# Output projection of a hybrid decoder layer: seven products of f16 halves in place of fp32r rows, one weight scale

## The diff under test

The output projection is done per quarter of 512 output columns on 2 x 2 blocks: `mixed` is cut in two groups of input channels and two groups of prompt tokens, the quarter of `w_o` in two groups of input channels and two of 256 columns (B11, B12, B21, B22). Seven products (P1 to P7) of block sums replace eight block products for the prompt; GpSimd forms the sums of weight blocks (T1 to T4), VectorE those of token blocks, and VectorE recombines the products into the output rows. Every operand is scaled and split into f16 halves, three matmuls per pair. The sample tokens are multiplied by the four blocks directly. In the last quarter one token tile of each pair is done first and the other after it, from operands that are kept. The branch weights share one scale, from a pass over both that runs in the convolution stage, and `w_o` has one scale, from a pass over it during the branches; the norms block by block fall away there. The diff, cut to its core:

```diff
+FIRST_ORDER = ("B11", "B12", "T3", "T1", "T2", "B21", "B22", "T4")
+LATER_ORDER = ("B11", "B12", "T1", "T2", "B21", "B22", "T3", "T4")
+PRODUCT = dict(B11="P1", B21="P2", T1="P5", B22="P3", T2="P6", T3="P7", T4="P4")
...
+                if 0 <= n - EARLY_FROM - 1 < KC:
+                    load_early(n - EARLY_FROM - 1)
...
             for n in range(N_BR, N_WO):
-                split_scaled(n, 1.0, a_back)
-            for n in range(N_WO, N_END - 2):
-                split_lo(n, n % 2)
...
+                split_low(n)
+
+            for q in range(WP):
+                raw_q = wo_raw[q % 2]
+
+                def sum_of(name, h, first, second):
+                    c = slice(h * WK // 2, (h + 1) * WK // 2)
+                    a, b, out = [raw_q[SLOT[x]][:, c, :] for x in (first, second, name)]
+                    nc.gpsimd.tensor_tensor(out, a, b, ALU.subtract).then_inc(op_sum, 1)
...
+                for h in range(2):
+                    pool.wait_ge(op_lo, half_of(q, "T1", h) + 1)
+                    sum_of("T2", h, "B22", "T1")
...
+            def square_early(j):
+                act.wait_ge(early_here[j % 2], 16 + 32 * (j // 2 + 1))
+                nc.scalar.activation(squares[:, :], early_w[:, j % 2, :], ACT.Square, accum_out=early_sq[:, j:j + 1]
+                                     ).then_inc(early_squared, 1)
...
+            def mix_high(j):
+
+                act.wait_ge(mix_ready, j + 1)
+                two = slice(A_TWO, A_TWO + 2 * P) if j < WK else slice(A_TWO, A_TWO + 4 * P)
+                tokens = slice(0, 2 * P) if j < WK else slice(0, 4 * P)
+                nc.scalar.activation(tok[:, j, two], mix[:, j, tokens], ACT.Copy, scale=mix_scale)
...
+                act.wait_ge(mix_sums, j + 1)
...
+                nc.scalar.activation(tok[:, j - WK, 0:4 * P].rearrange("p (s t) -> p s t", s=2), sums_tmp[:, 0:2, :],
+                                     ACT.Copy, scale=mix_scale).then_inc(mix_hi, 1)
+                act.wait_ge(mix_lo, 2 * WK + 3 * (j - WK) + 1)
+                nc.scalar.activation(tok[:, j, 0:2 * P], sums_tmp[:, 2, :], ACT.Copy, scale=mix_scale
+                                     ).then_inc(mix_hi, 1)
...
+                for m in SQUARES_AT[j]:
+                    act.wait_ge(wo_here[0][m % 4], 16 + 16 * (m // 4 + 1))
...
+                    nc.scalar.activation(squares[:, :], wo_raw[0][m % 4][:, :, :].rearrange("p k c -> p (k c)"),
+                                         ACT.Square, accum_out=wo_sq[:, m:m + 1]).then_inc(wo_squared, 1)
...
+            def op_high(q, name, h):
...
+                    if o >= 4:
+                        act.wait_ge(op_used, o - 3)
+                    dst = half_ops[o % 4]
+                nc.scalar.activation(dst[:, 0, :, :], src, ACT.Copy, scale=wo_scale).then_inc(op_hi, 1)
...
+                    if q == 0 and at_op == 1:
+                        mix_high(KC - 1)
...
+            def op_low(q, name, h):
+
+                o = half_of(q, name, h)
+                op = kept_ops[name][h] if q == WP - 1 else half_ops[o % 4]
+                dve.wait_ge(op_hi, o + 1)
+                low_of(op[:, 1, :, :], wo_raw[q % 2][SLOT[name]][:, h * WK // 2:(h + 1) * WK // 2, :], wo_scale,
+                       op[:, 0, :, :]).then_inc(op_lo, 1)
...
+            def evict(q, name):
+                if name in ("B11", "B12"):
+                    return
+                dve.wait_ge(op_used, half_of(q, name, 1) + 1)
+                if name == "T1":
+                    add_product(q, "P5", 1, 1)
+                    add_product(q, "P5", 0, 1)
+                if name == "T2":
+                    make_u(q)
+                    for i, c in ((0, 1), (1, 0), (1, 1)):
+                        add_u(q, i, c)
+                if name == "B21":
+                    add_product(q, "P1", 0, 0)
+                    add_product(q, "P2", 0, 0)
+                if name == "B22":
+                    add_product(q, "P3", 0, 1)
+                    add_samples(q, 0)
+                    add_samples(q, 1)
+                if name == "T3":
+                    add_product(q, "P7", 1, 1)
+                    add_product(q, "P7", 1, 0)
+                if name == "T4":
+                    add_product(q, "P4", 1, 0)
...
+            for w in range(2, 8 * WP):
+                q, name = w // 8, pair_order(w // 8)[w % 8]
+                for h in range(2):
+                    op_low(q, name, h)
+                if w == 7:
+                    for before in range(6):
+                        evict_nth(before)
+                if w > 7:
+                    evict_nth(w - 2)
+            evict_nth(8 * WP - 2)
+            evict_nth(8 * WP - 1)
...
+                if t == 1:
+                    dve.wait_ge(row_out, 5)
+                    make_u(end, 1)
+                    add_u(end, 0, 1, 1)
+                    add_product(end, "P1", 0, 0, 1)
...
-            with pe.Fori(0, 3) as i:
-                for r in range(4):
-                    pe.wait_ge(mlo_ready, 2 * (4 * r + 4))
-                    rows_block(N_WO + r + i * 4, (N_WO + r) % 2, mhi, mlo, 4 * r, r == 0, r == 3, y_out,
-                               i * TILES if r == 0 else None, bank=Y_BANK)
...
+            def product(name, op, h, a, bank, first, last):
+
+                k0, hi, lo = tokens_of[name]
+                for c in range(WK // 2):
+                    k = k0 + h * WK // 2 + c
+                    for m, (x, b) in enumerate(((hi, 0), (lo, 0), (hi, 1))):
+                        ins = mm(ps[:, bank, a * WB:(a + 1) * WB], tok[:, k, x + a * P:x + (a + 1) * P], op[:, b, c, :],
+                                 start=(first and h == 0 and c == 0 and m == 0),
+                                 stop=(last and h == 1 and c == WK // 2 - 1 and m == 2))
+                return ins
...
+                    both = (ps[:, 6, cols], tok[:, k, A_SAMPLE:A_SAMPLE + 128], op[:, 0, c, :])
+                    high = (ps[0:64, 6, cols], tok[:, k, A_SAMPLE:A_SAMPLE + 64], op[:, 1, c, :])
...
+            pe.wait_ge(br_taken, KC - 1)
+            pe.wait_ge(mix_lo, 2 * WK)
+            for q in range(WP):
+                for name in pair_order(q):
+                    kind = PRODUCT.get(name)
+                    for h in range(2):
+                        op = kept_ops[name][h] if q == WP - 1 else half_ops[half_of(q, name, h) % 4]
+                        pe.wait_ge(op_lo, half_of(q, name, h) + 1)
+                        if q == 0 and name not in ("B11", "B12", "T3"):
+                            own = {"T1": 2, "T2": 2, "B22": 3}.get(name, 1)
+                            pe.wait_ge(mix_lo, 2 * WK + 3 * (3 + 4 * h) + own)
+                        if name in SLOTS:
+                            if q and name == "B11" and h == 0:
+                                pe.wait_ge(out_step, EVICTED[q - 1]["B22"])
+                            ins = sample_product(name, op, h)
...
+                            for a in range(2 if q < WP - 1 else 1):
+                                ins = product(name, op, h, a, BANKS[q][kind], a == 0, q == WP - 1 or a == 1)
+                        ins.then_inc(op_used, 1)
+
+            for name in ("B11", "T1", "T2", "B21", "B22", "T3", "T4"):
+                pe.wait_ge(out_step, EVICTED[WP - 1][FREED_BY[PRODUCT[name]]])
+                for h in range(2):
+                    ins = product(name, kept_ops[name][h], h, 1, BANKS[WP - 1][PRODUCT[name]], True, True)
+                ins.then_inc(row_out, 1)
```

More of the change, by code:

```diff
@@ L145, in landed_after @@
     total, out = [0, 0], []
-    for n in range(N_END):
-        total[n % 2] += 32 if N_BR <= n < N_WO else 16
+    for n in range(N_WO):
+        total[n % 2] += 32 if n >= N_BR else 16
         out.append(total[n % 2])
@@ L152, with pair_order, half_of, op_sum_at @@
 LANDED = landed_after()
+WP, WB, WK = 4, 256, 8
+SLOT = dict(B11=0, T1=0, T2=0, B12=1, T3=1, B21=2, T4=2, B22=3)
+SLOTS = ("B11", "B12", "B21", "B22")
+SUMS = ("T1", "T3", "T2", "T4")
+FIRST_ORDER = ("B11", "B12", "T3", "T1", "T2", "B21", "B22", "T4")
+LATER_ORDER = ("B11", "B12", "T1", "T2", "B21", "B22", "T3", "T4")
+PRODUCT = dict(B11="P1", B21="P2", T1="P5", B22="P3", T2="P6", T3="P7", T4="P4")
+EARLY_FROM = N_CU + 2
+SQUARED_BY = (0, 2, 4, 7, 10, 12, 14, 16, 16)
+SQUARES_AT = ((), (0, 1), (2,), (3,), (4,), (5, 6), (7,), (8, 9), (10,), (11,), (12,), (13,), (14,), (15,), (), ())
+MIX_DOWN = 2.0 ** -13
+ONE_BITS = 254 * 2.0 ** 23
+def pair_order(q):
+    return FIRST_ORDER if q == 0 else LATER_ORDER
+def half_of(q, name, h):
+    return 16 * q + 2 * pair_order(q).index(name) + h
+def op_sum_at(q, name, h=1):
+    return 8 * q + 2 * SUMS.index(name) + h + 1
+def quarter_landed(q):
+    return 16 * (q // 2 + 2 + (3 if q % 2 == 0 else 0))
+EVICTS = dict(B11=0, B12=0, T1=2, T2=4, B21=2, B22=5, T3=2, T4=1)
+FREED_BY = dict(P1="B21", P2="B21", P3="B22", P4="T4", P5="T1", P6="T2", P7="T3")
+def product_banks():
```

(86 more changed lines are left out.)

393 lines of the change are left out of this document (261 added, 132 removed).

## What the kernel has to compute

```python
def merge_and_norm(x, attn, za, c, zc, gt, ln_conv_g, ln_conv_b, w_att_out, w_conv_out, w_o, ln_post_g, ln_post_b):
    a_br = (attn * jax.nn.silu(za)) @ w_att_out
    c_br = (jax.nn.silu(layer_norm(c, ln_conv_g, ln_conv_b)) * jax.nn.silu(zc)) @ w_conv_out
    gate = jax.nn.sigmoid(gt.astype(jnp.float32)).astype(x.dtype)
    mixed = gate[..., 0, :] * a_br + gate[..., 1, :] * c_br
    return layer_norm(DEEPNORM_ALPHA * x + mixed @ w_o, ln_post_g, ln_post_b)
```

## The kernel as it stood

| what | value |
|---|---|
| time, median of 3 | 1504.43 us |
| profiled execution: span | 1502.7 us |
| TensorE matmul busy | 1489.3 us (99%) |
| ScalarE busy | 887.8 us (59%) |
| VectorE busy | 678.3 us (45%) |
| GpSimd busy | 668.7 us (44%) |
| chain that ended last | TensorE 97% |
| bytes moved | 174.11 MB, mean 116 GB/s |

### Profiler output for the unedited kernel

One profiled execution on the slowest core, in us unless ns is written; L12 is line 12 of the kernel. 1 busy time (PEld: TensorE's weight loads), 2 busy tenths in 40 slices (PEclk: granted clock), 3 DMA queues, 4 the chain that ended last, 5 costly groups with the idle time before them and its releaser, 6 DMA issues.

```text
span 1502.7 us, 28644 instructions
## 1 busy us (share of the span) xinstructions
PE 1489.3 (99%) x11036; PEld 1165.8 (78%) x11036; DVE 678.3 (45%) x1444; ACT 887.8 (59%) x1218; POOL 668.7 (44%) x665
## 2 busy tenths in 40 slices
PE   9999999999999999999999999999999999999997
PEld 9955677887777777777777777877777777888885
DVE  4244677762341010118888888594232222121028
ACT  5798756666665565665566666778876665221120
POOL 5344434433332443365555555775444444333350
PEclk9999999999999999999999999999999999999999
DMA  7334342333334555633333333334454444722213
GB/s 269 85 85 120 89 121 78 86 104 91 89 107 116 157 145 141 198 93 99 90 85 85 85 85 85 103 80 121 120 154 126 148 120 147 287 87 84 84 56 126
DMA packets 246595, 174.11 MB, mean 116 GB/s; under 512 B 10449, under 2 KB 222897, under 8 KB 245631
## 3 DMA queue, kind: packets, MB, share of 16 engines
q1 hardware_dynamic: 241319, 162.00, 37.3%
q10 hardware_dynamic: 5160, 10.48, 1.9%
HBM read 156.31 MB, written 16.87 MB: 115 GB/s over the span
## 4 chain that ended last, share of the span: by engine, by line
PE 97%; ACT 2%; DVE 0%; issue 0%; DVEq 0%; POOL 0%; ACTq 0%
PE ps L1837 61%; PE ps L2211 13%; PE ps L1808 12%; PE ps L1909 3%; PE ps L1975 1%; PE ps L2104 1%; PE ps L1805 1%; PE ps L1804 1%; PE ps L2094 1%; ACT x L1016 1%; PE ps L2063 1%; ACT whi L961 0%; ACT squares L943 0%; ACT scaled L960 0%; PE ps L2002 0%; PE ps L2012 0%
## 5 line engine op out<-in xcount | busy, mean ns | idle before, releaser
L1837 PE MATMUL ps<-x,whi 128*128 128x288 f16 (+2 forms) x4864 | 925.4, 290 | 0.0
L1837 PE MATMUL ps<-x,wlo 128*128 128x288 f16 (+2 forms) x2432 | 706.4, 290 | 0.0
L1837 PEld LDWEIGHTS ps<-x,whi 128*128 128x128 f16 x4864 | 471.5, 98 | 148.2 <-issue 8.4
L826 POOL TENSOR_TENSOR wlo<-scaled,whi 128x1024 f16<-128x1024 f32 x192 | 410.5, 2160 | 313.1 <-ACT whi L961 313.1
L1837 PEld LDWEIGHTS ps<-x,wlo 128*128 128x128 f16 x2432 | 237.9, 98 | 71.2
L960 ACT ACTIVATE scaled<-raw,few 128x1024 f32<-128x1024 f32 x192 | 219.5, 1143 | 16.4 <-ACT tmp_gate L1110 7.2
L961 ACT ACTIVATE whi<-raw,few 128x1024 f16<-128x1024 f32 x192 | 218.5, 1138 | 0.0
L950 ACT ACTIVATE few<-ps 128x1 f32<-128x1 f32 x96 | 16.3, 170 | 340.4 <-PE ps L1848 328.2
L2211 PE MATMUL ps<-b,whi 128*128 128x288 f16 x1024 | 188.5, 286 | 0.0
L943 ACT ACTIVATE squares<-raw 128x2048 bf16<-128x2048 f32 x95 | 180.3, 1898 | 0.0
L1635 DVE SCALAR_TENSOR_TENSOR ps<-U,dwT,ps 128x512 f32<-128x512 f32 x232 | 175.2, 755 | 0.0
(11 more groups left out here) (308 smaller groups left out, 1483.0 us busy)
## 6 DMA issues: line engine op xcount, KB each, us to landing
raw<-in_w_in_dram SPq DMA_DIRECT2D x82, 1024.0 KB, 5.7
raw<-in_w_o_dram SPq DMA_DIRECT2D x16, 1024.0 KB, 5.0
both_gates<-gates_dram SPq DMA_DIRECT2D x16, 576.0 KB, 6.8
raw<-in_w_att_out_dram SPq DMA_DIRECT2D x16, 512.0 KB, 4.1
raw<-in_w_conv_out_dram SPq DMA_DIRECT2D x16, 512.0 KB, 5.4
gates_dram<-tmp_gate ACTq DMA_DIRECT2D x24, 288.0 KB, 2.1
vpage<-in_cache_v_dram SPq DMA_DIRECT2D x32, 128.0 KB, 2.8
kTs<-in_cache_k_dram SPq DMA_DIRECT2D x64, 64.0 KB, 1.8
```

What stands on the lines that cost most here:

```text
L826: ins = nc.gpsimd.tensor_tensor(wlo16[:, buf, c], scaled[:, c], whi16[:, buf, c], ALU.subtract)
L1837: ins = mm(ps[:, bank + half, 0:width], w[b][:, k, :], x16[:, k, x, t0 + half * width:t0 + (half + 1) * width], start=(k == 0 and m == 0), ...
```

## Measured

Run time went up by 3.4%.

The time is 1555.66 us (median of 4 runs, 1553.77 to 1559.17) against 1504.39 us before: ratio 1.0344, 95% interval 1.033 to 1.0359. The change is slower by 51 us. The prediction was 1500 us, within 1490 to 1511.

What follows compares the result with a forecast made beforehand. TensorE was taken to set the time, with VectorE bounding the last quarter and end: 1289 + 128 + 12 + 32 + 37 + 3 = 1501, less about 2, plus 1.7, about 1500 us; range 1490 to 1511.

Steps and rivals of the forecast that it cites:

- the small losses: Branches and output stage: later weight split 4 us, third operand's wait 3, second quarter's first sample product 4; 12 in the sum.
- Only the column count matters: Output stage, TensorE: f16 costs no less per column than fp32r; 1600 matmuls of 256 columns at 0.107 us, 171 us, 32 less.
- that fits three times: Output stage, first three quarters: VectorE's low halves, adds and statistics take about 38 of TensorE's 43 us per quarter.
- No term ahead of the branches: Stages before the branches: the forecast priced no change there and kept the output stage's start near 1289 us.
- The last quarter, then five rows and twelve adds on VectorE, 37 us, and the store 2.9: End of output stage: VectorE about 32 us against TensorE's 25, then 37 covering TensorE's remaining 18, then the store.
- 4 us in the branches, as ScalarE's split starts later: From the ninth branch block on, weight split behind a longer chain of halves: about 0.7 us per 11.7 us block.
- Waits of TensorE of 3 us at the output stage's third operand and 4 us at the second quarter's first sample product: Output stage: third operand waits for the last mix; the sample product waits for evictions held back in the first quarter.
- The strongest way to the other side, 1515: Output stage, middle quarters: split chain over ScalarE, VectorE, GpSimd lags, TensorE waits about 1 us per operand; slower overall 0.25.

## Review

### Why the prediction was wrong

**The main cause.** The change is slower by 51 us because three costs appear that a count of columns and of operations, at the lengths of the trace before, doesn't contain. (1) A loop in the convolution stage, between the loads of an early pass over the branch weights and the squares that free its buffers, 24.8 us: giving that pass four buffers instead of two, with nothing else changed, took the time from 1555.7 to 1530.9. (2) The sample tokens' matmuls alternate between 128- and 64-wide weight tiles, and each change costs 0.11 us. (3) GpSimd's differences of weight blocks and VectorE's low halves (what rounding a block to f16 leaves over) block each other. With the loop repaired, one weight shape alone gave 12.8 us and leaving out nearly all of the differences alone 11.2; both together gave 34.0, down to 1496.9. These three are the miss: 1496.9 + 34.0 + 24.8 = 1555.7. (With fills in place of the differences the last kernel took 1499.0.)

What the forecast did count was nearly right, in part because two errors offset each other. In the kernel of 1496.9 us the output stage began at 1288.9 (1289 in the forecast); from there to the last quarter's first low half it took 133 us (138 with the small losses), for that quarter's operands 35 (32), for the rows and adds behind them 37 (37) and for the store 2.6 (3).

**Point by point.**

- *"Only the column count matters", 171 us of TensorE, 32 less than before.* Failed. The 1344 prompt matmuls issue at 0.109 us, near the 0.107 expected. The 256 sample matmuls issue at 0.22, because their weights alternate between 128 x 128 and 128 x 64. That makes 1344 x 0.109 + 256 x 0.22 = 203 us, as much as the 203 before: the whole gain in columns is gone. With the four 128-wide matmuls of a half operand put ahead of its four 64-wide ones, eight took 1.09 us in place of 1.76, with one shape 0.87: 0.11 us per change of shape. The weight load after a change starts only with its own matmul, and between equal shapes 0.10 us ahead of it. The Trainium skill's page "TensorEngine Tiling (Array Packing)", § Key Properties, says that changing the tiling mode drains the engine. The trace fits that beside 256 columns in f16; beside 512 columns in fp32r it doesn't: the kernel before pays 0.004 us (0.231 to 0.227), its loads start 0.22 us ahead, and one shape there changed nothing (1503.4 us, ratio 0.9985 to 1.0005). How much came back depended on VectorE: 12.8 us with GpSimd's differences in place, 22.8 without them (1519.7 to 1496.9).
- *Sixteen low halves per quarter at 1.28 us, VectorE 38 of TensorE's 43 us, "that fits three times".* Failed by size. The 1.28 us was read from a stretch where GpSimd did nothing. In the changed kernel the 64 low halves add up to about 109 us, 27 more than 64 x 1.28, single ones taking 3.37: they overlap with GpSimd's differences, which stretch as well, from 2.34 to 3.3 us. They block each other only while GpSimd reads: fills that write the same tiles and read nothing left every low half at 1.28 us and gave 19.1 of the 21.2 us that leaving out the differences gives. A low half that began 1.26 us into a difference ended 1.08 us after the difference did, and a difference that began 0.16 us into a low half took 3.32 us in place of 2.34: what starts second waits. The Trainium skill's page "SBUF — State Buffer", § Who interferes with whom, has the rule: a VectorE instruction with two inputs in SBUF contends with a GpSimd instruction that reads SBUF, not with one that only writes it. It calls such contention an exclusive lock. The runs agree with both: 1.28 us beside fills, up to 3.37 beside differences.
- *No term ahead of the branches.* Failed: the early pass was taken as free, since ScalarE and the DMA engines had room. Room wasn't the matter. The wait for an early buffer (168.6 us of the issuing queue's time between 400 and 900) stands in the queue that also issues the next input tile. So that issue had to wait for the square of an early tile, which ScalarE does only after the square of the input tile that landed last. The turn, landing 8.6 us, two squares, issue, took about 14 us against TensorE's 12. With four buffers the same bytes and squares cost nothing.
- *The last quarter, then five rows and twelve adds on VectorE, 37 us, and the store 2.9.* The mechanism held. In the run with one shape and four buffers VectorE's work from the first row's statistics to the end took 36.7 us and the store 2.7, and TensorE was done 21 us earlier. The last quarter's operands took VectorE 39 us where 32 were expected, with the hold-ups in them.
- *4 us in the branches, as ScalarE's split starts later.* Too much: the branches took 189.2 us where they had taken 188.5.
- *Waits of TensorE of 3 us at the output stage's third operand and 4 us at the second quarter's first sample product.* Both waits are there, 3.0 and 2.3 us; with one shape, where TensorE runs ahead, 6.4 and 3.9.
- *The sums.* Sixteen low halves at 1.28 us and twenty-one adds and statistics at 0.73 make 36 us per quarter, not 38, and the smaller losses of 4, 3 and 4 make 11, where 12 stand in the sum. Neither bears on the miss.
- *The strongest way to the other side, 1515: the chain of split, difference and split doesn't keep two operands ahead, and TensorE waits about 1 us per operand in the middle quarters.* It named the right engines, not the mechanism. TensorE's waits in the output stage add up to 9.3 us (3.0, 2.3 and 4.0), none of them for an operand of the middle quarters. The forecast's 15 us lie between what the differences cost beside two weight shapes (11.2) and beside one (21.2). Reordering VectorE's work, which a chain of plain waits should answer to, gave nothing beside the differences (1518.6 to 1518.1) and 2.7 us without them.

**What stays open.** No version that leaves nothing out of the changed kernel beat the kernel before: the best took 1518.1 us. Moving the differences to VectorE doesn't help (1518.8). A schedule in which they fall only beside VectorE's reads of PSUM wasn't tried; such an add of 128 x 512, with one operand in PSUM, kept its 0.74 us inside a difference of 3.32. That it is the reading and not the kind of instruction that blocks VectorE rests on fills in place of differences, which change both. Why a weight load after a change of shape is held back in f16 beside 256 columns, and not in fp32r beside 512, is open.

### What to carry to other kernels

A duration read from a trace holds for the neighbours that it had there: before it is used for an operation with two SBUF operands, look whether the other of VectorE and GpSimd will read SBUF at that time, and before columns are counted for short matmuls, look whether the weight shape changes between them. A wait put into a queue delays all that stands behind it, so ask what it waits for, and whether that waits for something further down the same queue. Where two causes cover each other, each alone gives little: take both away before calling either small.

### What the runs showed of the hardware that was not expected

- A change between 128- and 64-wide weights costs 0.11 us per change beside 256 columns in f16 (eight matmuls: 0.87, 1.09 and 1.76 us for none, two and eight changes), and next to nothing beside 512 columns in fp32r. In the first case the load after a change starts only with its own matmul, in the second 0.22 us ahead of it.
- GpSimd's differences block VectorE's instructions with two operands in SBUF even when these are short: a subtraction of 128 x 256 that takes 0.43 us took 2.46 in the last branch block. Fills on GpSimd don't.
- Two of TensorE's three waits in the output stage after, those of 3.0 and 4.0 us, were followed by some five microseconds at less than full clock (0.66 from 1330 to 1335 and from 1490 to 1495); after the one of 2.3 us it stayed at 1.00, though in the kernel with four early buffers it fell there too (0.82 and 0.84 in two such stretches). After the 3.0 us wait the granted clock is 0.68 in the next five microseconds, a mean between the levels of 1.2 and 2.4 GHz, and 20 matmuls start in them where 46 would at 0.109 us (part of the wait lies in the same stretch):

```profile
1324.00:1329.00 5.00, 3.33 (x16) 1.45 (x15) 4.40 (x8) 2.41 (x5) 1.27 (x1) 1.00 1.01 332
1329.00:1334.00 5.00, 3.71 (x20) 2.75 (x21) 4.83 (x4) 3.60 (x4) 1.04 (x1) 0.68 1.09 312
```
